# Two raw weight buffers in turn, squares dumped into tiles of their own, key weights loaded in halves, and new step orders in a hybrid attention and GLA block on eight cores

### What does this kernel compute?

```python
h = rms_norm(x, g_in)                                  # x (1, 4096, 1024) f32
proj = einsum('bsd,de->bse', h, w_in)
qa, ka, va, za, qb, kb, vb, zb, a_lr, gate_a, gate_b = split(proj)
# A: 8 heads, 2 kv heads of 64, window 128, a learned sink per head
qa, ka = partial_rope(qa, positions), partial_rope(ka, positions)
oa = sliding_window_gqa_sinks(qa, ka, va, attn_sinks) * silu(za)
ya = oa @ w_out_a                                      # 512 -> 1024
# B: gated linear attention, 4 heads, key 64, value 128, a state carried over the sequence
log_a = log_sigmoid(a_lr @ w_alpha_up + b_alpha) / 16
ob = gla_chunked(qb, kb, vb, log_a)
ob = rms_norm_per_head(ob) * g_gla_norm * silu(zb)
yb = ob @ w_out_b
merged = sigmoid(gate_a) * ya + sigmoid(gate_b) * yb
out = rms_norm(x + merged @ w_o, g_final)
```

### What was edited?

- The raw weight buffer becomes two, used in turn by the chunk's parity; a quarter waits for the split of the chunk two before. Each buffer has its own pair of semaphores.
- The squares' unused element results go into tiles of their own (four of 512 columns) and no longer into the low part of the weight buffer, so the squares wait no more until that buffer's last reader is done. In the second stage they go over `merged2` up to chunk 11, and over `ptc` from chunk 12 on, once attention has finished with it.
- The key weights come in two transfers instead of four; x block 0 is loaded ahead of the positions, and the gains of the norm and further x blocks ahead of the constants.
- The step lists of all engines are written anew; the steps themselves are the same but for the loads.
- Small tiles are packed into two, and the scratch for dynamic DMA is set to 256.

```diff
     "SYNC": """
-        pos:0 xl:0 wl:0,0 wl:0,1 gin:0 wl:0,2 wl:0,3 cst:0 xl:1 xl:2 xl:3 al:0 xl:4 xl:5 wl:1,0 wl:1,1 wl:1,2 xl:6
-        wl:1,3 xl:7 dt:5 xl:8 up:0 xl:9 wl:2,0 wl:2,1 dt:6 wl:2,2 wl:2,3 dt:7 xl:11 xl:10 dt:8 xl:12 dt:9 xl:13 wl:3,0
...
+        xl:0 pos:0 kl:0 gin:0 kl:1 xl:2 xl:1 xl:3 wl:1,0 wl:1,1 xl:5 cst:0 xl:4 xl:6 wl:1,2 wl:2,0 al:0 wl:1,3 wl:2,1
+        wl:2,2 wl:2,3 xl:7 up:0 dt:5 xl:8 xl:9 dt:6 wl:3,0 dt:7 xl:11 dt:8 xl:12 xl:10 wl:3,1 wl:3,2 dt:9 xl:14 wl:3,3
+        xl:13 dt:10 xl:15 xl:16 dt:11 dt:12 wl:4,0 xl:17 wl:4,1 wl:4,2 wl:4,3 dt:13 dt:14 xl:18 dt:15 xl:19 xl:20 xl:21
...
     "VECTOR": """
-        r0:0 r2:0 wq:0,0 s:0 wq:0,1 ang:0 te:0 ws:0 r0:1 wh:0,0 wh:0,1 wh:0,2 wh:0,3 r2:1 ang:1 s:1 r0:2 ang:2 r2:2 te:1
...
+        ang:0 r0:0 r2:0 wq:0,0 s:0 wq:0,1 te:0 ws:0 r0:1 wh:0,0 wh:0,1 wh:0,2 wh:0,3 r2:1 ang:1 s:1 ang:2 r0:2 r0:3 r2:2
...
+    "SYNC": """
+        wl:8,0 wl:8,1 wl:9,0 wl:8,2 wl:8,3 wl:9,1 wl:9,2 wl:9,3 wl:10,0 wl:10,1 wl:10,2 wl:10,3 ot:1 wl:11,0 wl:11,1
+        ot:0 wl:11,2 wl:11,3 ot:2 xo:1 wl:12,0 wl:12,1 wl:12,2 wl:12,3 wl:13,0 xo:0 wl:13,1 wl:13,2 xo:2 wl:13,3 xo:3
+        end:0 end:1 end:2 end:3""",
...
-    "SYNC": """
-        wl:8,0 wl:8,1 wl:8,2 wl:8,3 wl:9,0 wl:9,1 wl:9,2 wl:9,3 wl:10,0 wl:10,1 wl:10,2 wl:10,3 ot:0 ot:1 wl:11,0
-        wl:11,1 wl:11,2 xo:0 wl:11,3 ot:2 xo:1 wl:12,0 wl:12,1 wl:12,2 wl:12,3 wl:13,0 wl:13,1 wl:13,2 wl:13,3 xo:2 xo:3
-        end:0 end:1 end:2 end:3""",
...
-        stage = sb("stage", [P, KT * 512])
+        stage = [sb(f"stage{i}", [P, KT * 512]) for i in range(2)]
...
-        s_raw = [sem("chunk_loaded_first"), sem("chunk_loaded_last")]
+        s_raw = [[sem(f"chunk_loaded_{half}_{i}") for half in ("first", "last")] for i in range(2)]
...
         def raw(c):
 
-            place = proj[NB - 1] if c == C_KB else stage
+            place = proj[NB - 1] if c == C_KB else stage[c % 2]
             return place[:, 0:KT * WIDTH[c]].rearrange("p (k n) -> p k n", k=KT)
...
+        def load_keys(sp, half):
+
+            k = slice(half * KT // 2, (half + 1) * KT // 2)
+            sp.dma_start(raw(C_KB)[:, k], w_keys[:, k]).then_inc(s_raw[0][half], 16)
+
         def load_chunk(sp, c, quarter):
 
-            if c > C_KVQ:
-                split_done(sp, c - 1)
-            elif c == C_KVQ:
-                sp.wait_ge(s_wsq, quarter // 2 + 1)
-                sp.wait_ge(s_wsq0, quarter // 2 + 1)
+            if c > 2:
+                split_done(sp, c - 2)
+            elif c == 2:
+                sp.wait_ge(s_raw[0][quarter // 2], 16)
             k = slice(2 * quarter, 2 * quarter + 2)
-            src = w_keys if c == C_KB else w_chunks[c - 1]
-            sp.dma_start(raw(c)[:, k], src[:, k]).then_inc(s_raw[quarter // 2], 16)
-
-        def chunk_squares(act, c, dump, half):
+            sp.dma_start(raw(c)[:, k], w_chunks[c - 1][:, k]).then_inc(s_raw[c % 2][quarter // 2], 16)
+
+        def chunk_loaded(eng, c, half):
+
+            eng.wait_ge(s_raw[c % 2][half], 32 * (c // 2) + (16 if c % 2 == 0 else 32))
+
+        def chunk_squares(act, c, half, dump):
 
             if c == 0 and half == 0:
                 act.wait_ge(s_gin, 16)
-            act.wait_ge(s_raw[half], 32 * (c + 1))
+            chunk_loaded(act, c, half)
+            need(act, s_wsq, 2 * c + half)
             first, rows = half * KT // 2, KT // 4 if c == 0 else KT // 2
             for k in range(first, first + rows):
-                last = act.activation(dump[k], raw(c)[:, k, :], ACT.Square,
+                last = act.activation(dump[k % 4], raw(c)[:, k, :], ACT.Square,
                                       scale=gains(c)[:, k:k + 1], accum_out=wsq[:, c, k:k + 1])
             last.then_inc(s_wsq, 1)
 
@@ -398,7 +406,7 @@
                 dve.wait_ge(s_gin, 16)
                 dve.tensor_tensor(gain_sq[:, :], gain_in[:, :], gain_in[:, :], ALU.mult).then_inc(s_gsq, 1)
                 dve.wait_ge(s_gsq, 1)
-            dve.wait_ge(s_raw[half], 32)
+            chunk_loaded(dve, C_KB, half)
...
+            squares = sa("squares", [P, 4, 512], F16)
...
                     if kind == "wq":
-                        target_free(act, n)
-                        chunk_squares(act, n, [weights(n)[:, 1, k, :] for k in range(KT)], key[2])
+                        chunk_squares(act, n, key[2], [squares[:, k, 0:WIDTH[n]] for k in range(4)])
...
-            mtop, mrow, msc, minv, sscale = [sa(nm, [P, n]) for nm, n in (
-                ("mtop", 4), ("mrow", 2), ("msc", 2), ("minv", 2), ("sscale", 2))]
+            few = sa("few", [P, 20])
+            mtop, mrow, msc, minv, sscale, omax, oinv, opow, tick = [few[:, a:b] for a, b in (
+                (0, 4), (4, 6), (6, 8), (8, 10), (10, 12), (12, 14), (14, 16), (16, 18), (18, 20))]
             mx, mm, nm, dsk, es, rsum, den, rden = [sa(nm_, [P, HEADS]) for nm_ in (
                 "mx", "mm", "nm", "dsk", "es", "rsum", "den", "rden")]
-            ss4, var4, ln4, y4, nt4, r4 = [sa(nm_, [P, BH]) for nm_ in ("ss4", "var4", "ln4", "y4", "nt4", "r4")]
-            omax = sa("omax", [P, 2])
-            oinv = sa("oinv", [P, 2])
-            opow = sa("opow", [P, 2])
-            tick = sa("tick", [P, 2])
+            per_head = sa("per_head", [P, 6, BH])
+            ss4, var4, ln4, y4, nt4, r4 = [per_head[:, i, :] for i in range(6)]
...
+            squares_early = merged2[:, :].bitcast(F16)
+            squares_late = ptc[:, :, :, :].rearrange("p a h k -> p (a h k)")
...
+                        if u == 2:
+                            pool.wait_ge(s_wsq, 2 * C_WO0)
...
                     if kind == "wq":
-                        if n > C_GB0:
-                            target_free2(act, n)
-                            chunk_squares(act, n, [weights2(n)[:, 1, k, :] for k in range(KT)], key[2])
-                        else:
-                            chunk_squares(act, n, [o16[k // 4][:, k // 2 % 2, k % 2 * 512:(k % 2 + 1) * 512]
-                                                   for k in range(KT)], key[2])
+                        if n >= C_WO0:
+                            act.wait_ge(s_pvo, NB)
+                        place = squares_late if n >= C_WO0 else squares_early
+                        chunk_squares(act, n, key[2], [place[:, k * 512:(k + 1) * 512] for k in range(4)])
...
-    nc = bacc.Bacc("TRN2", target_bir_lowering=False, num_devices=NCORES)
+    nc = bacc.Bacc("TRN2", target_bir_lowering=False, num_devices=NCORES, dynamic_dma_scratch_size=256)
```

More of the change, by code:

```diff
@@ L132 @@
     "SYNC": """
-        pos:0 xl:0 wl:0,0 wl:0,1 gin:0 wl:0,2 wl:0,3 cst:0 xl:1 xl:2 xl:3 al:0 xl:4 xl:5 wl:1,0 wl:1,1 wl:1,2 xl:6
-        wl:1,3 xl:7 dt:5 xl:8 up:0 xl:9 wl:2,0 wl:2,1 dt:6 wl:2,2 wl:2,3 dt:7 xl:11 xl:10 dt:8 xl:12 dt:9 xl:13 wl:3,0
-        xl:14 wl:3,1 xl:15 dt:10 wl:3,2 wl:3,3 xl:16 dt:11 xl:17 dt:12 wl:4,0 dt:13 wl:4,1 wl:4,2 xl:18 dt:14 xl:19
-        wl:4,3 dt:15 xl:20 xl:21 dt:16 wl:5,0 wl:5,1 wl:5,2 dt:17 wl:5,3 xl:22 dt:18 xl:23 dt:19 xl:24 dt:20 xl:25 dt:21
-        xl:26 dt:22 xl:27 xl:28 dt:23 dt:24 xl:29 dt:25 xl:30 dt:26 wl:6,0 wl:6,1 wl:6,2 dt:27 wl:6,3 dt:28 xl:31 dt:29
@@ L138 @@
-        dt:30 dt:31 wl:7,0 wl:7,1 wl:7,2 wl:7,3""",
-    "TENSOR": """
[L140 to L149, removed]
@@ L150 @@
-    "SCALAR": """
[L151 to L163, removed]
@@ L164 @@
-    "VECTOR": """
-        r0:0 r2:0 wq:0,0 s:0 wq:0,1 ang:0 te:0 ws:0 r0:1 wh:0,0 wh:0,1 wh:0,2 wh:0,3 r2:1 ang:1 s:1 r0:2 ang:2 r2:2 te:1
[L166 to L178, removed]
@@ new lines @@
+        xl:0 pos:0 kl:0 gin:0 kl:1 xl:2 xl:1 xl:3 wl:1,0 wl:1,1 xl:5 cst:0 xl:4 xl:6 wl:1,2 wl:2,0 al:0 wl:1,3 wl:2,1
+        wl:2,2 wl:2,3 xl:7 up:0 dt:5 xl:8 xl:9 dt:6 wl:3,0 dt:7 xl:11 dt:8 xl:12 xl:10 wl:3,1 wl:3,2 dt:9 xl:14 wl:3,3
+        xl:13 dt:10 xl:15 xl:16 dt:11 dt:12 wl:4,0 xl:17 wl:4,1 wl:4,2 wl:4,3 dt:13 dt:14 xl:18 dt:15 xl:19 xl:20 xl:21
+        dt:16 wl:5,0 wl:5,1 wl:5,2 wl:5,3 dt:17 xl:22 dt:18 xl:23 dt:19 xl:25 dt:20 xl:24 dt:21 dt:22 dt:23 xl:26 xl:28
+        xl:27 dt:24 xl:29 dt:25 xl:30 dt:26 wl:6,0 wl:6,1 wl:6,2 dt:27 wl:6,3 dt:28 xl:31 dt:29 dt:30 dt:31 wl:7,0
@@ new lines @@
+        wl:7,1 wl:7,2 wl:7,3""",
+    "TENSOR": """
+        t:0 wr:0 u:0,0 t:1 u:0,1 t:2 u:0,2 t:3 u:0,3 t:4 wr:1 k:0 u:1,0 a:0 k:1 z:0 u:1,1 a:1 c:0 z:1 k:2 m:0,0 c:1 k:3
+        a:2 wr:2 m:0,1 m:1,0 z:2 u:1,2 a:3 k:4 u:1,3 z:3 m:1,1 a:4 c:2 k:5 uh:0,0 c:3 m:2,0 z:4 m:2,1 u:2,0 a:5 k:6
+        m:3,0 c:4 z:5 m:3,1 u:2,1 a:6 k:7 z:6 wr:3 m:4,0 c:5 m:4,1 u:2,2 k:8 a:7 u:2,3 z:7 k:9 a:8 m:5,0 c:6 u:3,0 c:7
+        m:5,1 m:6,0 z:8 u:3,1 a:9 m:6,1 u:3,2 k:10 wr:4 z:9 c:8 m:7,0 m:7,1 k:11 u:3,3 a:10 m:8,0 z:10 c:9 m:8,1 u:4,0
+        a:11 k:12 c:10 z:11 m:9,0 m:9,1 a:12 u:4,1 z:12 c:11 m:10,0 wr:5 k:13 m:10,1 m:11,0 m:11,1 a:13 k:14 z:13 u:4,2
+        a:14 c:12 k:15 c:13 z:14 u:4,3 a:15 m:12,0 m:12,1 z:15 c:14 k:16 m:13,0 m:13,1 m:14,0 a:16 m:14,1 c:15 z:16 k:17
```

(60 more changed lines are left out.)

23 lines of the change are left out of this document (13 added, 10 removed).

### What did one profiled run look like?

How to read it: one execution, slowest core, us unless ns; L and a number is a source line. 1 busy time by engine, 2 the same in 40 slices (tenths; PEclk the granted TensorE clock), 3 DMA queues, 4 the chain that set the end, 5 groups by cost and what they waited for, 6 DMA issues and landing times. The chain is left out here.

```text
span 584.8 us, 9690 instructions; the slowest of 8 cores (578.6 to 584.8 us)
## 1 busy us (share of the span) xinstructions
PE 530.9 (91%) x3253; PEld 305.1 (52%) x3253; DVE 387.2 (66%) x1000; ACT 379.2 (65%) x922; POOL 138.4 (24%) x231
## 2 busy tenths in 40 slices
...
GB/s 167 272 73 142 222 180 164 190 45 108 181 143 147 142 136 99 169 199 191 37 73 145 1 1 2 143 2 145 2 155 61 1 168 87 143 1 249 4 37 108
DMA packets 77405, 66.30 MB, mean 113 GB/s; under 512 B 64838, under 2 KB 64940, under 8 KB 77356
## 3 DMA queue, kind: packets, MB, share of 16 engines
...
## 5 line engine op out<-in xcount | busy, mean ns | idle before, releaser
L459 PE MATMUL bank<-wbuf,hTo 128*128 128x512 f16 x1152 | 259.1, 383 | 4.3 <-DVE wbuf L449 1.6
L459 PEld LDWEIGHTS bank<-wbuf,hTo 128*128 128x128 f16 x1152 | 112.9, 99 | 139.4 <-issue 9.9
L822 PE MATMUL bank<-x,kw 128*128 128x512 f16 x336 | 79.2, 379 | 0.4 <-POOL kw L673 0.4
L459 PE MATMUL bank<-wkey,hTr 128*128 128x272 f16 x648 | 79.5, 279 | 0.0
L449 DVE SCALAR_TENSOR_TENSOR wbuf<-stage,wgi,wbuf 128x512 f16<-128x512 f32 x96 | 69.4, 767 | 6.9 <-ACT wbuf L437 3.3
L459 PEld LDWEIGHTS bank<-wkey,hTr 128*128 128x128 f16 x648 | 62.7, 98 | 13.8 <-DMA hTr<-x 0.3
L915 DVE SCALAR_TENSOR_TENSOR x<-xin,rstd,x 128x1024 f16<-128x1024 f32 x32 | 42.2, 1320 | 20.5 <-ACT x L701 20.0
L391 ACT ACTIVATE wbuf<-stage,gain_in 128x512 f16<-128x512 f32 x64 | 45.3, 710 | 7.4 <-DMA stage<-w_chunks 7.3
L437 ACT ACTIVATE wbuf<-stage,wgi 128x512 f16<-128x512 f32 x62 | 41.1, 712 | 13.6 <-DVE wgi L422 7.7
L822 PEld LDWEIGHTS bank<-x,kw 128*128 128x128 f16 x336 | 32.1, 98 | 33.5 <-POOL kw L673 1.9
L701 ACT ACTIVATE x<-xin,rstd 128x1024 f16<-128x1024 f32 x32 | 36.5, 1142 | 16.5 <-PE bank L822 13.8
...
## 6 DMA issues: line engine op xcount, KB each, us to landing
...
hTr<-x SPq DMA_TRANSPOSE x27, 5.1
up<-kw SPq DMA_DIRECT2D x3, 8.5 KB
```

What stands on the lines that cost most here:

```text
L459: last = pe.matmul(o, lhs[:, l, k0 + k, :], rhs[:, r, k0 + k, cols], start=k == n == 0, stop=k == kn - 1 and n == 2)
L822: last = pe.matmul(bank[4 + 2 * p + half][:, :], kw16[n % 2][:, l, p * P:(p + 1) * P], xs[:, r, half * 512:(half + 1) * 512], start=n == i ...
```

### How fast was the old version?

| what | us |
|---|---|
| median of 3 runs | 585.2 |
| profiled execution, span of its slowest core (spans of all: 578.6 to 584.8) | 584.8 |
| TensorE busy | 530.9 (91%) |
| VectorE busy | 387.2 (66%) |
| ScalarE busy | 379.2 (65%) |
| GpSimd busy | 138.4 (24%) |
| TensorE's last product ends | 578.2 |
| longest waits of TensorE: first scaled x block / split key weights / normalised GLA output (L1736) | 10.6 / 5.3 / 3.8 |
| ScalarE waits for the raw quarter of chunk 12 | 5.0 |
| key weights, first piece issued / fourth piece issued | 1.73 / up to 5.19 |
| scale of the key weights ready (L422 ends) / their split begins on ScalarE (L437) | 16.10 / 17.41 |
| angle steps after the position cast (L847) ahead of that scale | 0.67 |

### Faster or slower?

The kernel now needs 3.6% more time.

The changed kernel takes 606.2 us (median of 4 runs, 604.92 to 609.07) against 585.2 us: ratio 1.0361, 95% interval 1.0333 to 1.0389. It is 21 us slower.

The account below looks back on a forecast made before the run. TensorE, busy 530.9 of 584.8 us, sets the end; only its idle time before 75 us and after 350 us can shrink. 585.2 - 3 (start) - 3 (late part) = 579.2 us, range 574 to 584.5 us.

Parts of the forecast that it names:

- From 75 to 350 us TensorE idles only 2.9 us, so nothing can be won there: Middle stretch: TensorE, which sets the end, is almost never idle, so earlier loads or freer buffers gain nothing there.
- 3 us from the start: First 75 us, where TensorE idles 25.3 us: earlier blocks and keys save 3 us in all.
- 0.5 us for the first block: At the start: x blocks loaded ahead of the constants were estimated to save 0.5 us for the first block.
- 2 us for the keys: At the start: earlier blocks, key weights in two transfers and the position cast moved away save 2 us.
- its wait of 5.3 us for the split keys: At the start, before the change: TensorE waits 5.3 us for the split key weights.
- 3 us from the second buffer and the squares' tile: After 350 us: weight-chunk and squares waits vanish, up to 5.4 us, 3 counted since freed time runs into remaining waits.
- that weight chunk: Late part: ScalarE stood 5.0 us for one chunk, its single raw buffer loaded only after the previous chunk's split.
- The named way to the slower side: After 350 us: new order delays steps TensorE needs, 2 us more waits appear than vanish, 587 us; slower 0.10.

### Why was the prediction wrong?

The change gave the kernel two raw weight buffers, tiles of their own for the squares, earlier loads at the start, and new step lists for every engine. Forecast: 579.2 us, faster. Measured: 606.2 us, slower. The main cause is the new step lists: with these buffers, tiles and loads kept and only the lists set back to the old ones, the kernel took 584.5 us, 0.9982 (0.9963 to 1.0002) of the time before, so the lists cost all of the 21 us.

- **From 75 to 350 us TensorE idles only 2.9 us, so nothing can be won there.** True, and the step that failed: it was read as a stretch without risk, and the sum (585.2 - 3 - 3) has no term for the new lists at all. A stretch that can't gain can lose. TensorE idles 14.3 us there after the change, and the first stage ends 14.7 us later on the mean of the cores. The forecast priced the new lists only as 2 us of a side case, and put that case behind 350 us; the larger part of the loss fell into the stretch it had set aside.
- **Where the 14.7 us went.** The first stage (up to the last product of x and decayed keys) ended at 324.8 us with all old lists and at 339.5 us in the changed kernel. With a load list that has the x blocks in numeric order it ended at 337.5 us with the new engine lists. With that load list and the old engine lists it ended at 326.1 us on four cores and at 331.7 to 333.7 us on four on which the clock fell twice for a few us; all eight give 329.2 us. So 8 to 11 us are the engines' own orders, at most 2 us the order of the x loads, and the rest is the remainder of the load list. About 6 us of the engines' part lie behind about 200 us, on every core that could be compared: with the new order TensorE idled 6.2 us there, 4.2 us of it in waits of 0.3 to 1.1 us for the chain that makes the decayed keys (VectorE, ScalarE, GpSimd), and with the old order 1.2 us. What the engines' new order costs ahead of 200 us, 5 us or nothing, stays open: setting back that part alone brought nothing on the two cores that can be compared, with a new wait of 1.32 us where the two orders meet.
- **3 us from the start.** Missed. The two terms named (0.5 us for the first block, 2 us for the keys) add up to 2.5 us. The first block came sooner than priced: over the eight cores TensorE's first transpose begins 1.7 us earlier (10.1 to 8.4 us on the mean). The keys did not follow: TensorE began them at 18.2 us before and 17.9 us after, and the fifth key product at 44.4 and 45.2 us. The forecast was read from the core on which the keys began latest (19.49 us; the others 17.31 to 18.62 us), so its wait of 5.3 us for the split keys was 4.1 us elsewhere.
- **3 us from the second buffer and the squares' tile.** The wait was rightly named and went: under the old lists ScalarE's wait for that weight chunk fell from 2.8 to 5.5 us over the cores to 0.9 us or less. The gain was oversized: the second stage got 1.0 us shorter on the mean of the cores. ScalarE takes its steps in order, and between the two halves of these squares stands at VectorE's scale of the merged block, on one core 13.2 us instead of 9.4 us in all such waits; TensorE's wait for the squares' sum stayed at 1.45 to 1.47 us on every core. Before, it was 2.31 to 3.00 us on four cores, and 1.45 to 1.59 us on the other four, which had nothing to gain. The core that the forecast was read from is one of the first four: between the two traces its second stage got 3.5 us shorter.
- **The named way to the slower side**, a ScalarE or VectorE step in front of one that TensorE needs, in the second stage: right in kind, and too small. With old lists in the first stage and new ones in the second, the kernel took 1.0163 (1.0077 to 1.0250) of the time before. The second stage takes 262.1 us, 5.4 us more than before and 6.4 us more than under old lists in the same buffers. 2.8 us of these 6.4 us went when VectorE's split of chunk 11 was put back in one piece ahead of the gating work, and GpSimd's work behind it. In the changed kernel three of these VectorE steps took 5.0 us beside GpSimd's gating; alone, 0.7 us for a low part and 0.5 us for a high part. The other 3.6 us were not divided; TensorE's waits of 5.0 us for the state update and 3.2 us for a gate copy were still there when that spot was put back. Under the old lists it has neither, but waits 3.8 us for the normalised GLA output and 2.4 us for VectorE's tile `q` (L1724) instead.
